# Mamba-2 scan of a hybrid decoder on 8 cores: one product per half chunk for the exponents, set-up and v tiles among the attention

**Profiler page.** The page is one execution under the profiler, slowest core; times in us unless marked ns, Lnnn a source line. Parts: engine busy times, 40 slices in busy tenths (PEclk is TensorE's granted clock), DMA queues, the critical chain, the costliest instruction groups (busy, mean ns, idle before and its releaser), DMA issues.

```text
span 970.6 us, 19288 instructions; the slowest of 8 cores (960.0 to 970.6 us)
## 1 busy us (share of the span) xinstructions
PE 885.5 (91%) x6856; PEld 481.6 (50%) x6856; DVE 578.4 (60%) x984; ACT 514.0 (53%) x882; POOL 161.9 (17%) x192
## 2 busy tenths in 40 slices
PE   2788998998999999999998899999988999998986
PEld 1334544556656555555554345555543555444433
DVE  3679995716766658989867772462452633333332
ACT  3566877456777567877772125555761322322210
POOL 2300001011002100000002232100330234233300
PEclk9989999899999999999999899999998999999999
DMA  9962104529302403030102039854899389999841
GB/s 213 207 85 88 55 2 44 74 30 181 48 2 33 67 2 45 1 45 2 23 23 45 22 55 128 118 82 67 119 167 216 98 199 238 220 214 234 209 141 54
DMA packets 101576, 94.54 MB, mean 97 GB/s; under 512 B 6114, under 2 KB 83714, under 8 KB 101484
## 3 DMA queue, kind: packets, MB, share of 16 engines
q0 software_dynamic: 54832, 43.10, 34.2%
q1 hardware_dynamic: 46652, 50.22, 17.2%
HBM read 116.16 MB, written 20.24 MB: 141 GB/s over the span
## 4 chain that ended last, share of the span: by engine, by line
PE 64%; DMA 16%; DVE 8%; issue 5%; ACT 4%; SPq 1%; POOL 0%; DVEq 0%; ACTq 0%; POOLq 0%
PE pp L747 22%; PE pp L911 11%; PE pp L1159 8%; DMA o_ssm_s<-ar 6%; PE pp L975 4%; DMA ring<-w_in 3%; DMA o_ssm_s<-mix 3%; DMA ar<-c_utri_s 2%; DMA o_mk<-mix 2%; PE pp L877 2%; PE pp L1067 1%; DVE ar L1301 1%; PE pp L923 1%; PE pp L939 1%; PE pp L853 1%
## 5 line engine op out<-in xcount | busy, mean ns | idle before, releaser
L747 PE MATMUL pp<-hn,ring 128*128 128x512 bf16 (+1 forms) x1120 | 230.2, 358 | 9.8 <-ACT hn L1846 4.2
L747 PEld LDWEIGHTS pp<-hn,ring 128*128 128x128 bf16 x1120 | 97.0, 99 | 113.7 <-issue 17.4
L911 PE MATMUL pp<-hn,ring 128*128 128x512 bf16 (+1 forms) x640 | 124.6, 342 | 4.3 <-DVE mix L1546 1.8
L1357 DVE SCALAR_TENSOR_TENSOR mix<-pp,ar,mix 128x509 f32<-128x509 f32 (+1 forms) x144 | 97.4, 738 | 19.6 <-ACT mix L1856 19.1
L1159 PE MATMUL pp<-hn,mix 128*128 128x512 bf16 (+1 forms) x420 | 96.2, 381 | 0.0
L1713 DVE TENSOR_TENSOR ar<-pp,ar 128x512 f32<-128x512 f32 (+1 forms) x34 | 23.2, 690 | 115.8 <-PE pp L1159 105.6
L577 POOL TENSOR_TENSOR ar<-ar 128x1 f32<-128x1 f32 (+1 forms) x53 | 37.5, 708 | 308.8 <-DVE ar L1720 137.1
L911 PEld LDWEIGHTS pp<-hn,ring 128*128 128x128 bf16 x640 | 53.3, 98 | 60.5 <-issue 8.5
L1159 PE MATMUL pp<-ring,mix 128*128 128x512 bf16 (+1 forms) x300 | 74.7, 399 | 3.6 <-DVE mix L1822 3.6
L1159 PEld LDWEIGHTS pp<-hn,mix 128*128 128x128 bf16 (+1 forms) x420 | 41.8, 99 | 50.3 <-issue 1.9
L975 PE MATMUL pp<-ring,hn 128*128 128x512 bf16 (+1 forms) x272 | 61.5, 383 | 0.0
(11 more groups left out here) (301 smaller groups left out, 1605.1 us busy)
## 6 DMA issues: line engine op xcount, KB each, us to landing
ring<-w_in POOLq DMA_DIRECT2D x27, 512.0 KB, 11.0
ar<-x_p SPq DMA_DIRECT2D x20, 512.0 KB, 8.5
ar<-ck POOLq DMA_DIRECT2D x16, 512.0 KB, 7.0
ar<-cv POOLq DMA_DIRECT2D x16, 512.0 KB, 9.2
y_p<-ar SPq DMA_DIRECT2D x16, 512.0 KB, 5.6
mix<-x_p SPq DMA_DIRECT2D x12, 512.0 KB, 7.3
ar<-st_ssm SPq DMA_DIRECT2D x22, 256.0 KB, 8.2
o_ssm_s<-ar SPq DMA_DIRECT2D x22, 256.0 KB, 8.3
```

Of the source, the lines that this page charges most:

```text
L747: ins = e.matmul(bank(b)[:, 0:n], w[:, k, (c % 2) * 128:(c % 2) * 128 + 128], hnT[:, k, lo:lo + n], start=k == 0, stop=k == 7)
L911: ins = e.matmul(bank(b)[:, 0:n], w[:, k, (c % 2) * 128:(c % 2) * 128 + 128], hnT[:, k, lo:lo + n], start=k == 0, stop=k == 7)
L1357: e.scalar_tensor_tensor(to, row[:, 0:509 + kk] if q == 0 else row[:, kk:kk + 509], cwc[:, c, 1 + kk:2 + kk], to, ALU.mult, ALU.add).then_ ...
```

**Starting point.**

- time, median of 3 runs: 973.31 us (969.12 to 974.84)
- span of the profiled execution, slowest of 8 cores: 970.6 us
- spans of the cores: 960.0 to 970.6 us
- TensorE busy: 885.5 us (91%), 6856 instructions
- VectorE busy: 578.4 us (60%), 984 instructions
- ScalarE busy: 514.0 us (53%), 882 instructions
- GpSimd busy: 161.9 us (17%), 192 instructions
- chain that ended last: PE 64%, DMA 16%, DVE 8%, issue 5%, ACT 4%
- HBM: 116.16 MB read, 20.24 MB written

**Computes.**

```python
acum = jnp.cumsum(dt * a.reshape(SSM_GROUPS, hg), axis=2)        # per chunk of 128
diff = acum[:, :, :, None] - acum[:, :, None, :]
decay = jnp.exp(jnp.where(causal, diff, -jnp.inf))
xdt = x * dt[..., None]
cb = jnp.einsum('bclgn,bcsgn->bclsg', cm, bm)
y_diag = jnp.einsum('bclsg,bclsgk,bcsgkp->bclgkp', cb, decay, xdt)
to_end = jnp.exp(acum[:, :, -1:] - acum)
chunk_states = jnp.einsum('bclgn,bclgk,bclgkp->bcgkpn', bm, to_end, xdt)
h = h * exp(acum[:, :, -1]) + chunk_states                       # from chunk to chunk
y_off = jnp.einsum('bclgn,bcgkpn,bclgk->bclgkp', cm, h_prev, jnp.exp(acum))
y = y_diag + y_off + d_skip * x                                  # then gated by silu(z), normed by group
a_out = u * (tril(w_s) @ layernorm(v) + b_s) * silu(gate)        # gMLP branch
c_out = softmax(q k / 16) v * silu(mg)                           # memory attention, 4 heads
y = x + concat(a_out, b_out, c_out) @ w_out                      # then one RMSNorm
```

**Change tried.**

- The exponents of a chunk, mask included, come from one product of 91 rows for each half of its positions (E), into which the differences are already built: 64 rows make the mask, 24 carry the keys' three parts, 3 the positions' three parts. The split parts are written to DRAM and read back in the two layouts, two chunks at a time, by SyncE's queue.
- The row exponents' second use, weighting C for the carried state, goes: C times the carried state is one 512-wide product (U) into bank 7, VectorE weights its rows by exp(acum), and four products with the identity add the turned result to the output's bank, also bank 7.
- The first step of each group copies the state instead of adding to it, and its output has no carried part.
- The gMLP set-up and the v tiles are put into the lists, among the attention's tiles; the loads for them start earlier. Banks 2 and 3 join the v tiles' ring.
- All lists are in a new order. Memory is laid out anew, the memory for descriptors that the program asks for is 8192 bytes, and the arena grows by 8192 bytes.
- VectorE still weights the inputs of the states (D).

```diff
-    nc = bass.Bass("TRN2", target_bir_lowering=False)
+    nc = bass.Bass("TRN2", target_bir_lowering=False, dynamic_dma_scratch_size=8192)
...
+    acw = nc.dram_tensor("acw", [96, 2048], BF16).ap()
...
-    ARENA = 57120
+    ARENA = 65312
...
-    Tr = alloc(2048, BF16)
...
-    below = alloc(128, BF16)
...
+    eac = alloc(256).rearrange("p (i h) -> p i h", i=16)
+    St = alloc(4 * 256, BF16).rearrange("p (u c x) -> p u c x", u=2, c=2)
+    Mv = alloc(4 * 1024, BF16).rearrange("p (u c x) -> p u c x", u=2, c=2)
     ssd0 = top[0]
-    Gd = [alloc(1024, BF16) for i in range(2)]; eR = [alloc(1024, BF16) for i in range(2)]
+    Gd = [alloc(1024, BF16) for i in range(2)]; offs = [alloc(512, BF16) for i in range(2)]
     xsbm = [alloc(640, BF16) for i in range(2)]; xdtE = [alloc(512, BF16) for i in range(2)]
     cbm = alloc(128, BF16)
+    top[0] = max(top[0], ssd0 + 12224)
...
+    Tr = mix[:, (C0 + 4096) * 2:(C0 + 5120) * 2]
...
     PE_SCAN = pieces("""
-        F.0 R.0 z.3 F.1 z.4 mka.0.0 mkb.0.0 mka.0.1 L.0 mkb.0.1 mka.1.0 R.1 mkb.1.0 Y.0 P.0 L.1 mka.1.1 P.1 mkb.1.1 R.2 Y.1 kT.0 L.2 F.2 kT.1 mva.0.0 mvb.0.0
-        mva.0.1 P.2 R.3 mvb.0.1 Y.2 F.3 L.3 R.4 P.3 Y.3 F.4 L.4 mva.1.0 F.5 mvb.1.0 R.5 Y.4 P.4 qa.1.0 L.5 F.6 qb.1.0 qs.1.4 qa.1.1 R.6 Y.5 P.5 qb.1.1 L.6 P.6
...
+        mka.1.1 mka.1.0 F.0 mkb.1.1 E.0 F.1 mkb.1.0 z.3 P.0 z.4 Y.0 E.1 P.1 mka.0.0 U.1 kT.1 mkb.0.0 E.2 F.2 Y.1 mka.0.1 E.3 U.2 mkb.0.1 P.2 Y.2 kT.0 F.3
+        E.4 U.3 qs.1.4 qa.1.0 qa.0.0 qb.1.0 qa.0.1 qb.0.0 P.3 Y.3 qs.0.4 qb.0.1 U.4 qa.1.1 F.4 qb.1.1 E.5 mva.0.0 mva.0.1 P.4 qa.1.2 Y.4 qa.0.2 F.5 E.6
...
+        qa.7.3 qa.4.3 qb.7.3 P.18 qb.4.3 U.18 E.19 F.19 N.0.1 qs.6.4 S.0.0 Y.18 P.19 gs.4.4 E.20 qa.6.3 U.19 F.20 qb.6.3 qa.5.1 Y.19 qb.5.1 E.21 ga.1.0 U.20
+        P.20 gb.1.0 ga.0.3 F.21 gb.0.3 T.0.0 Y.20 S.0.2 P.21 E.22 qa.4.1 U.21 ga.0.0 qb.4.1 Y.21 F.22 gb.0.0 qa.6.0 U.22 E.23 qb.6.0 P.22 qa.6.1 B.0.1
+        qb.6.1 Y.22 F.23 qa.7.1 E.24 qb.7.1 N.0.2 P.23 U.23 qa.5.3 F.24 qb.5.3 Y.23 qs.7.4 E.25 qa.7.2 U.24 B.0.2 qb.7.2 P.24 Y.24 qa.5.2 F.25 qb.5.2 ga.1.1
+        E.26 U.25 gb.1.1 P.25 N.0.3 Y.25 F.26 E.27 A.0.0.1 ga.0.2 U.26 ga.3.0 gb.0.2 gb.3.0 P.26 Y.26 A.0.0.0 E.28 F.27 T.0.1 ga.2.0 U.27 S.0.3 P.27 gb.2.0
+        qa.4.0 F.28 qb.4.0 Y.27 ga.0.1 E.29 gb.0.1 U.28 qa.6.2 P.28 qb.6.2 Y.28 F.29 gs.3.4 qa.4.2 U.29 E.30 qb.4.2 P.29 A.0.1.0 Y.29 F.30 qs.4.4 A.0.1.1
+        E.31 U.30 ga.3.1 P.30 gb.3.1 T.0.2 Y.30 S.1.0 qs.5.4 F.31 A.0.2.0 U.31 A.0.2.1 ga.2.1 P.31 gb.2.1 ga.2.2 gb.2.2 Y.31 T.0.3 f.0 S.1.1 f.1 A.0.3.0
+        A.0.3.1 B.0.3 ga.3.2 ga.2.3 T.1.0 gb.2.3 S.1.2 gb.3.2 J.0 A.1.0.1 ga.3.3 A.1.0.0 gb.3.3 T.1.1 gs.2.4 N.1.0 S.1.3 J.1 A.1.1.0 ga.5.0 A.1.1.1 gb.5.0
+        T.1.2 ga.5.1 J.2 gb.5.1 S.2.0 B.1.0 v.2 v.0 gs.1.4 A.1.2.1 A.1.2.0 v.6 T.1.3 N.1.1 ga.4.0 S.2.1 gb.4.0 ga.4.1 A.1.3.1 A.1.3.0 gb.4.1 ga.5.2 T.2.0
+        gb.5.2 S.2.2 A.2.0.1 A.2.0.0 B.1.1 T.2.1 N.1.2 v.8 ga.5.3 A.2.1.0 gb.5.3 S.2.3 ga.4.2 ga.4.3 gb.4.2 gb.4.3 A.2.1.1 v.4 T.2.2 B.1.2 S.3.0 gs.5.4
+        A.2.2.0 A.2.2.1 ga.7.0 ga.6.1 gb.7.0 gb.6.1 T.2.3 N.1.3 S.3.1 ga.7.1 A.2.3.0 gb.7.1 A.2.3.1 ga.6.0 T.3.0 gb.6.0 ga.6.2 v.5 gb.6.2 S.3.2 v.1 A.3.0.1
+        A.3.0.0 ga.7.2 v.9 T.3.1 gb.7.2 S.3.3 A.3.1.1 A.3.1.0 v.3 T.3.2 v.7 ga.6.3 ga.7.3 A.3.2.1 A.3.2.0 gb.6.3 T.3.3 gb.7.3 v.14 A.3.3.0 A.3.3.1 v.10 v.16
+        v.11 B.1.3 v.12 gs.7.4 v.17 v.19 v.15 v.13 v.18 v.24 v.27 v.25 v.26 v.23 v.21 gs.6.4 v.22 v.20 v.28 v.30 v.29 v.31 v.33 v.32
...
 
+        for half in range(2):
+            sp.wait_ge(*A.at("dt", "T", half))
+            e.dma_start(out=acw[:, half * 1024:(half + 1) * 1024], in_=Tr[0:96, half * 1024:(half + 1) * 1024]).then_inc(*H.mark("acw"))
+        sp.wait_ge(*H.at("acw"))
+
+        def exponent_operands(b):
+
+            g, u, t0 = b // 8, b % 2, (b % 8) * 256
+            if b >= 2:
+                sp.wait_ge(*P.at("ssd", 2 * b - 3, "R"))
+            else:
+                sp.wait_ge(*W.at("masks"))
+                sp.wait_ge(*D.at("setup", "memset"))
+            for half in range(2):
+                e.dma_start(out=St[64:88, u, :, half * 128:(half + 1) * 128], in_=acw[48 + g * 24:72 + g * 24, t0:t0 + 256].rearrange("r (c s) -> r c s", c=2)).then_inc(*H.mark("ops%d" % u, b))
+            for c in range(2):
+                for half in range(2):
+                    l0 = t0 + c * 128 + half * 64
+                    e.dma_start(out=Mv[88:91, u, c, half * 512:(half + 1) * 512].rearrange("j (h l) -> j h l", h=8),
+                                in_=acw[g * 24:g * 24 + 24, l0:l0 + 64].rearrange("(j h) l -> j h l", j=3)).then_inc(*H.mark("ops%d" % u, b))
+
+        exponent_operands(0)
+        exponent_operands(1)
...
+        def spatial_weights():
+
+            sp.wait_ge(*P.at("ssd", "final", 1))
+            sp.wait_ge(*D.at("ssd", 31, "gated"))
+            for dst, src in ((wraw[:].rearrange("p (h s) -> p h s", h=8), gm_w.rearrange("h t s -> t h s")), (sel4[0:4, :], c_sel4), (same2[0:64, :], c_same_s),
+                             (nb2[0:1, :], gm_norm_b), (nb2[1:2, :].rearrange("p (j t) -> p j t", j=8), c_utri[0:1, :].unsqueeze(1).to_broadcast([1, 8, 128])),
+                             (rh2[1:2, :].rearrange("p (j t) -> p j t", j=8), gm_bs.unsqueeze(0))):
+                e.dma_start(out=dst, in_=src).then_inc(*H.mark("gmlp"))
...
+        def masks():
+
+            po.wait_ge(*D.at("setup", "memset"))
+            e.dma_start(out=St[0:64].rearrange("p u c x -> p (u c) x"), in_=c_stm.unsqueeze(1).to_broadcast([64, 4, 256])).then_inc(*W.mark("masks"))
+            e.dma_start(out=Mv[0:88].rearrange("p u c x -> p (u c) x"), in_=c_mvm.unsqueeze(1).to_broadcast([88, 4, 1024])).then_inc(*W.mark("masks"))
...
-        def exponent_rows(n):
-            g, i = n // 16, n % 16
-            t0 = i * 128
-            pe.wait_ge(*A.at("dt", "T", i // 8))
+        def exponents(n):
+
+            u, c = n // 2 % 2, n % 2
+            pe.wait_ge(*H.at("ops%d" % u, n // 2))
+            pe.wait_ge(*W.at("masks"))
             b = take(RB, ("R", n), (A, ("ssd", n, "G")), n=2)
-            for h in range(8):
-                ins = e.matmul(bank(b, 2)[:, h * 128:(h + 1) * 128], sel3[0:96, g * 8 + h:g * 8 + h + 1].to_broadcast([96, 128]), Tr[0:96, t0:t0 + 128], start=h % 4 == 0, stop=True, skip_group_check=True)
+            for half in range(2):
+                ins = e.matmul(bank(b + half), St[0:91, u, c, half * 128:(half + 1) * 128], Mv[0:91, u, c, half * 512:(half + 1) * 512], start=True, stop=True)
             ins.then_inc(*P.mark("ssd", n, "R"))
-
-        def lift(n):
-
-            g, i = n // 16, n % 16
-            t0 = i * 128
-            pe.wait_ge(*A.at("ssd", n, "eR"))
-            pe.wait_ge(*D.at("setup", "below"))
-            R = bank(ps.of("R", n), 2)
-            for half in range(2):
-                o = R[:, half * 512:(half + 1) * 512]
-                e.matmul(o, Tr[0:96, t0:t0 + 128], sel3[0:96, 16 + g * 8 + half * 4:20 + g * 8 + half * 4].unsqueeze(2).to_broadcast([96, 4, 128]), start=False, stop=True, skip_group_check=True)
-                ins = e.matmul(o, ident_b[:, :], below[:, :].unsqueeze(1).to_broadcast([128, 4, 128]), start=False, stop=True, skip_group_check=True)
-            ins.then_inc(*P.mark("ssd", n, "lift"))
 
         def state(n):
             pe.wait_ge(*D.at("ssd", n, "xdtE"))
             b = take((4,), ("psn", n), (D, ("ssd", n, "hT")))
             e.matmul(bank(b), xsbm[n % 2][:, 512:640], xdtE[n % 2][:, :], start=True, stop=True).then_inc(*P.mark("ssd", n, "psn"))
 
+        def carried(n):
+
+            g, i = n // 16, n % 16
+            b = take((7,), ("off", n), (D, ("ssd", n, "offs")))
+            pe.wait_ge(*A.at("ssd", n, "hTb"))
+            e.matmul(bank(b), bcT[:, 2 * g + 1, i * 128:(i + 1) * 128], hTb[n % 2][:, :], start=True, stop=True).then_inc(*P.mark("ssd", n, "off"))
+
         def out(n):
             g, i = n // 16, n % 16
             t0 = i * 128
             b = take((7,), ("yT", n), (D, ("ssd", n, "gated")))
-            pe.wait_ge(*D.at("ssd", n, "cTe"))
+            pe.wait_ge(*A.at("ssd", n, "xsbm"))
             pe.wait_ge(*D.at("ssd", n, "Gcb"))
-            pe.wait_ge(*A.at("ssd", n, "hTb"))
             pe.wait_ge(*D.at("setup", "diagD"))
             y = bank(b)
             for c in range(4):
                 e.matmul(y[:, c * 128:(c + 1) * 128], diagD[:, g * 4 + c, :], mixT[:, g * 4 + c, t0:t0 + 128], start=c == 0, stop=True, skip_group_check=True)
-            for c in range(4):
-                for part, of in ((xsbm[n % 2], Gd[n % 2]), (hTb[n % 2], eR[n % 2])):
-                    for h in (2 * c, 2 * c + 1):
-                        hh = h % 2
-                        ins = e.matmul(y[hh * 64:(hh + 1) * 64, c * 128:(c + 1) * 128], part[:, h * 64:(h + 1) * 64], of[:, h * 128:(h + 1) * 128],
-                                       start=False, stop=True, skip_group_check=True)
+            if i > 0:
+                pe.wait_ge(*D.at("ssd", n, "offs"))
```

(143 more changed lines are left out.)

306 lines of the change are left out of this document (133 added, 173 removed).

**Estimate beforehand.** The prediction took TensorE as the limit where the change acts, if VectorE and the new waits keep up. Its sum was 973 - 24 (matmuls) - 10 (waits) + 6 (given back) + 1 (DRAM copy) = 946 us, between 932 and 964.

**After the run.** Change in run time: -3.4%.

The changed kernel takes 936.92 us (median of 4 runs, 934.52 to 943.71) against 971.21 us (967.94 to 974.84) for the kernel before: a ratio of 0.9656, with an interval of 0.961 to 0.9702. The profiled execution took 943.71 us, with a span of 941.9 us on core 2, its slowest; the eight cores span 924.5 to 941.9 us.

What follows compares the result with a forecast made beforehand.

Steps and rivals of the forecast that it cites:

- Matmul time removed: In the scan on TensorE: 1.76 us of matmuls removed and 1.00 added per chunk, net 0.76, 24 us over 32 chunks.
- Less waiting: TensorE's waits for ScalarE's exponentials (5.6 us) mostly go, and about 5 us in the v stage: 10 us in the sum.
- the give-back: In the scan: 6 us lost again, as VectorE's work is pressed into less time and bank 7 serves two products a chunk.
- VectorE's order: Case for a slower kernel: the denser scan runs on VectorE's order, 30 us or more return, 980 us; slower had chance 0.04.
- The exponential that left ScalarE: In the scan: one exponential of about 1 us a chunk leaves ScalarE; TensorE's 5.6 us wait for it should mostly go.
- Set-up beside the attention: In the v stage: the spatial set-up placed beside the attention removes about 5 us of waiting.
- The copy through DRAM: Exponents copied ahead of the first chunk and between loads: latency seems hidden, one or two us at worst; 1 in the sum.
- Less memory for descriptors: Case for a slower kernel: with 8,192 bytes, loads arrive late in the last 300 us, 980 us; slower had chance 0.04.

**Why the kernel became faster, and what the forecast got right and wrong.**

**Main cause.** The stretch that the change touches, from the first matmul of the scan's lists to the last of the v tiles, went from 366.6 to 334.5 us (mean of the eight cores), and all other parts together moved by -1.4 us. Eight row products, four 512-wide lifts and eight head products per chunk gave way to three 512-wide products and four turns, which by the order of work is 22.6 us less for TensorE. TensorE's time is the limit here: with the two exponent products issued three times, which adds 28 us of matmuls, the stretch grew by 22.8 us. On one core TensorE was then busy 343.22 us against 316.52 us, and only 3.2 us of its idle time were filled. Some 10 us of the gain are not matmul time: idle time fell by 6.7 us (24.0 to 17.3 us on the two cores compared), and TensorE spent 3.4 instead of 10.2 us of the stretch at the lower of its clock's two levels. They belong to the new orders, the placement and ScalarE's lighter load together; of these the placement was undone alone, at a cost of 4.5 us.

**The condition.** The saving counts only because the orders were rewritten with it. With the new products in the orders of before, and the carried product as early as it can run, the stretch was 398.9 us, longer than before the change, and TensorE waited 33.0 us for that one product's state and bank. With some 3 us of other work ahead of it, it was 380.6 us, still longer than before. With the new orders but the v tiles and the set-up still behind the attention it was 339.0 us. How much of the step from 380.6 to 339.0 us a better hand-made old order would recover stays open. What the new orders would give with the old products was not tried; the kernel before idled 24.0 us in the stretch, and the matmul time itself cannot come from an order.

**Matmul time removed, 24 us forecast, 22.6 us measured: right, by prices that were off both ways.** The forecast took each price from a group's busy time divided by its count. For the eight row products that gave 0.61 us a chunk; from their first start to the next matmul's it is 0.45 us, since the end of the last one lies under the next matmul. For 512-wide products it gave 0.206 us, from a group that also holds 64-wide ones; in the order of work they follow each other at 0.22 us (440.57, 440.79, 441.01, 441.23), so the lift was 0.88 us and not 0.82. The output did not grow by 0.05 us as forecast: it took 0.89 us before and 0.88 us after, as four turns cost what eight head products had. A chunk fell by 0.68 us instead of 0.76, and the two chunks without a carried part by 1.12 us. The Trainium skill ("TensorE: Matmul & The Clock Gate", Back-to-back issue gap) gives about 216 ns for an isolated 512-wide step, and about 131 ns for one in a sustained stream of weight loads and matmuls. Here sixteen in such a stream took 216 ns each (445.07 to 448.52), so the measurement bears out the first figure and not the second.

**The clock, nothing forecast, some 3.4 us measured: a term that was missing.** TensorE's busy time in the stretch fell by 27.1 us and not by 22.6. The forecast had no term for the clock. Before, TensorE ran 10.2 us of the stretch at 1.2 GHz, in pieces at 240 and 537 us; after, 3.4 us at 431 us. Half of the difference, 3.4 us, is the estimate: with the new products in the old orders, 41.0 us more at that level than in the changed kernel went with 20.5 us more of busy time for the same matmuls. Some 1 us stays unassigned.

**Less waiting, 10 us forecast, 6 us given back: the give-back is the step that failed.** The 10 us went as forecast: TensorE's wait of 5.6 us for ScalarE's exponentials fell to 0.6 us, and the 5.0 us in the set-up to nothing. The forecast took back 6 us for a denser scan on VectorE and for bank 7, which now serves two products per chunk. Measured for these two are 4.4 us, on a core with all its records: the state product waits 2.6 us for VectorE, the carried product 1.0 us for its bank and its state, the output 0.8 us for the weighted rows. This is though VectorE is busy 274 of 334 us (82%), up from 276 of 368 (75%). New waits of the attention for ScalarE (3.0 and 2.5 us), and others that went, make up the rest: net, the forecast left 4 us and 6.7 us were measured. The danger was real and not small: it is the 33.0 us that the carried product waited in the old orders. The new ones put other matmuls between the state product, the narrowing, the carried product and the output. The forecast named VectorE's order among the strongest ways to a slower kernel, at 980 us; the old orders with room took 986.12 us in their profiled execution.

**The exponential that left ScalarE: its wait fell as forecast, its price in the new orders is higher.** The forecast gave it the 5.6 us that TensorE had waited for it. A second exponential right behind the first cost 13.6 us of stretch in the changed kernel; put aside, so that VectorE's operands came no later, 9.7 us. So about 10 us are ScalarE's load and the exponent banks' coming free later, seen as idle time of TensorE and as a granted clock of 0.97 to 0.99. This price holds for the new orders. In the change itself the exponential can have no more than a share of the 6.7 us of idle time and of the 3.4 us of the clock; how large a share stays open.

**Set-up beside the attention, 5 us forecast: right.** With the v tiles and the set-up alone put back behind the attention, the stretch was 4.5 us longer.

**The copy through DRAM, 1 us forecast: nothing seen.** The exponent products waited 0.7 us in all on the slowest core, 0.6 us of it for ScalarE, and no wait of theirs is for a transfer. The part ahead of the lists grew by 1.2 us, which is within the spread of the cores (205.3 to 211.1 us before, 205.7 to 215.9 us after).

**Less memory for descriptors, the other feared cause: no harm seen.** The input weights landed 8.4 us after their issue (11.0 before), the cached keys 6.4 (7.0), the cached values 9.6 (9.2), and the parts behind the stretch did not grow.

So 946 us was 9 us too high. In the stretch 28 us were forecast (24 + 10 - 6) and 32.1 us measured as the mean of the cores, 4.1 us more: some 2 us of busy time and 2 us of idle time. The parts behind the stretch fell by 2.6 us, which the forecast had left as they were. Another 2.1 us lie in the kernel before, which came out at 971.21 us beside the changed one, and at 973.31 us when the forecast was made. That the matmul term came within 1.4 us of the measured one is partly luck: the prices of the row products and of the 512-wide ones erred in opposite directions.

**What to carry to other kernels.**

Where one engine is the limit, count its time from the steps between starts in the order of work: a group's own length, or its busy time by its count, takes in an end that overlaps the next group (0.61 us for 0.45). Take the saving as real only if the new chain gets room: a product whose operand comes from another engine needs other work ahead of it, or it gives back more than it saves. Here some 3 us of it brought back 18 us of the stretch, and it was not enough. When a product, its weighting and its gating share one bank, ask first where each stands in each engine's order; a poor slot cost 33 us of waiting and a lower granted clock on top. Read such changes by the stretch they touch, on all cores: in the two kernels compared its cores lay within 5 us of each other, and the spans of the cores within 11 to 17 us.

**What the runs showed of the hardware.**

Waits can cost TensorE twice, the second time by its clock. For the same 2446 matmuls in the stretch (us; the time at 1.2 GHz is added up from the granted clock):

| kernel, core | busy | idle | at 1.2 GHz | granted clock |
|---|---|---|---|---|
| changed, core 6 | 316.5 | 17.3 | 3.4 | 0.99 |
| changed, core 1 | 320.5 | 15.7 | 13.7 | 0.98 |
| the exponential twice, core 1 | 322.9 | 25.3 | 13.7 | 0.98 |
| old orders with room, core 1 | 334.0 | 50.0 | 41.0 | 0.95 |
| old orders, core 4 | 337.0 | 63.0 | 44.4 | 0.94 |

In the kernel with the old orders, TensorE was busy 19.73 of 27.30 us at the full clock, idle for the 3.2 us right before a carried product at 455.24 us, and then ran at the lower level for 3.4 us:

```profile
428.20:455.50 27.30, 19.73 (x166) 11.05 (x165) 19.95 (x32) 14.17 (x34) 1.80 (x2) 1.00 0.32 41
455.50:458.90 3.40, 3.40 (x14) 1.47 (x13) 1.38 (x2) 0.86 (x2) 0.00 (x0) 0.52 0.02 5
```

But the same waits do not always bring the clock down. In the changed kernel the same piece of the order, with 56 matmuls busy 5.58 of 8.00 us, was followed by 10.2 us at the lower level on core 1, and on core 6 by none:

```profile
287.00:295.00 8.00, 5.58 (x56) 2.85 (x55) 7.04 (x13) 5.00 (x9) 0.87 (x1) 1.00 0.55 70
295.00:305.50 10.50, 10.04 (x84) 5.38 (x82) 8.52 (x11) 7.37 (x9) 4.19 (x2) 0.51 0.03 5
```

```profile
282.00:290.00 8.00, 5.58 (x56) 2.85 (x55) 7.04 (x13) 5.00 (x9) 0.88 (x1) 1.00 0.57 70
290.00:300.00 10.00, 6.48 (x86) 3.80 (x84) 9.16 (x12) 7.43 (x9) 4.45 (x3) 1.00 0.03 6
```

That one fall goes with the difference between the two cores, 4.0 us more of busy time for the same matmuls.

Mixing the v tiles' Gelu with the attention's Exp makes ScalarE change its table again and again. In the stretch after the change, the groups of its table loads on core 2:

```profile
L2126 ACT ACT_TABLE_LOAD x7 | 9.0, 1283 | 3.9 <-PE pp L1040 3.8
...
L2094 ACT ACT_TABLE_LOAD x6 | 7.7, 1283 | 4.0 <-DVE ar L1602 3.9
```

Thirteen loads of 1.283 us, 16.7 us, where the kernel before has one for all its v tiles. With the v tiles behind the attention ScalarE was busy 207 us in the stretch, with them beside it 222 us. The placement still gained 4.5 us, since TensorE is the limit, but ScalarE's load is not free: a second exponential per chunk, put where it delays nothing but the banks, cost 9.7 us. The Trainium skill ("ScalarE: Activation LUTs", What ACT_TABLE_LOAD costs) states 1283 ns for the load, which the trace shows to the nanosecond, and about 2.66 us with the drain for every switch. The difference of the two stretches, 15 us for 12 instructions more, shows no more than the load itself as busy time, and all the idle time ahead of the thirteen loads is 7.9 us, less than such a drain for each of them would be.
